# Broadcast rows loaded in the convolution, heads moved up by one half chunk, and a second reordering in the delta-rule stage

**Profiler page.** How to read it: one execution, slowest core, us unless ns; L and a number is a source line. 1 busy time by engine, 2 the same in 40 slices (tenths; PEclk the granted TensorE clock), 3 DMA queues, 4 the chain that set the end, 5 groups by cost and what they waited for, 6 DMA issues and landing times.

```text
span 1650.7 us, 21682 instructions
## 1 busy us (share of the span) xinstructions
PE 1563.1 (95%) x8686; PEld 1356.5 (82%) x8686; DVE 576.0 (35%) x1007; ACT 816.7 (49%) x1244; POOL 1169.0 (71%) x498
## 2 busy tenths in 40 slices
PE   5999989999799999999999998989999988999997
PEld 4888879999698889878878887977888877778886
DVE  3111017366875412331122586452113056421100
ACT  5444364375336445464454873235444465464443
POOL 5888868887557879388877873606887953278893
PEclk9999999999799999999999999999999989999998
DMA  6555545564544555265555542004555532155561
GB/s 218 187 190 194 192 154 182 176 211 149 173 142 149 188 170 199 85 212 189 178 166 191 190 154 77 1 26 140 190 191 192 192 127 78 52 179 178 185 201 48
DMA packets 71860, 259.79 MB, mean 157 GB/s; under 512 B 7984, under 2 KB 8784, under 8 KB 71504
## 3 DMA queue, kind: packets, MB, share of 16 engines
q1 hardware_dynamic: 68832, 249.59, 45.6%
q10 hardware_dynamic: 2928, 8.81, 1.5%
HBM read 257.29 MB, written 1.08 MB: 157 GB/s over the span
## 4 chain that ended last, share of the span: by engine, by line
PE 88%; ACT 5%; DVE 5%; issue 1%; DMA 1%; POOL 1%; ACTq 0%; DVEq 0%
PE bank L501 13%; PE bank L503 13%; PE bank L502 13%; PE bank L530 6%; PE bank L532 6%; PE bank L531 5%; PE bank L471 5%; PE bank L473 5%; PE bank L472 5%; PE bank L640 1%; PE bank L954 1%; PE bank L966 1%; ACT w_hi L1170 1%; PE bank L965 1%; PE bank L1083 1%
## 5 line engine op out<-in xcount | busy, mean ns | idle before, releaser
L414 POOL TENSOR_TENSOR w_lo<-raw,w_hi 128x1024 fp32r<-128x1024 f32 x474 | 1140.9, 2431 | 385.1 <-ACT w_hi L1170 384.6
L1170 ACT ACTIVATE w_hi<-raw 128x1024 fp32r<-128x1024 f32 x474 | 487.7, 1056 | 401.8 <-PE bank L503 183.2
L501 PE MATMUL bank<-w_hi,u_hi 128*128 128x512 f32 x880 | 350.4, 398 | 26.5 <-POOL w_lo L414 18.7
L503 PE MATMUL bank<-w_hi,u_lo 128*128 128x512 f32 x880 | 345.0, 392 | 0.0
L502 PE MATMUL bank<-w_lo,u_hi 128*128 128x512 f32 x880 | 344.6, 392 | 0.0
L501 PEld LDWEIGHTS bank<-w_hi,u_hi 128*128 128x128 f32 x880 | 166.5, 189 | 61.1 <-POOL w_lo L414 19.1
L471 PE MATMUL bank<-u_hi,w_hi 128*128 128x256 f32 x688 | 196.9, 286 | 1.7 <-DVE ones_at L2145 1.7
L503 PEld LDWEIGHTS bank<-w_hi,u_lo 128*128 128x128 f32 x880 | 166.3, 189 | 35.6
L472 PE MATMUL bank<-u_lo,w_hi 128*128 128x256 f32 x688 | 194.6, 283 | 0.0
L473 PE MATMUL bank<-u_hi,w_lo 128*128 128x256 f32 x688 | 194.6, 283 | 0.0
L502 PEld LDWEIGHTS bank<-w_lo,u_hi 128*128 128x128 f32 x880 | 166.7, 189 | 33.0
(11 more groups left out here) (397 smaller groups left out, 2120.7 us busy)
## 6 DMA issues: line engine op xcount, KB each, us to landing
raw<-in_w SPq DMA_DIRECT2D x474, 512.0 KB, 4.3
bc<-acs_scratch ACTq DMA_DIRECT2D x8, 512.0 KB, 4.4
mem_t<-in_mem ACTq DMA_DIRECT2D x2, 1024.0 KB, 7.0
xf<-in_x ACTq DMA_DIRECT2D x2, 512.0 KB, 8.4
out<-out_t SPq DMA_DIRECT2D x4, 256.0 KB, 2.8
lvl<-in_lvl ACTq DMA_DIRECT2D x1, 448.0 KB, 5.5
band<-in_band ACTq DMA_DIRECT2D x1, 256.0 KB, 4.9
tri<-in_tri ACTq DMA_DIRECT2D x1, 192.0 KB, 7.7
```

The source lines that it names most:

```text
L414: nc.gpsimd.tensor_tensor(w_lo[:, q % RAW, :], raw[:, q % RAW, :], w_hi[:, q % HI, :].bitcast(F32), ALU.subtract).then_inc(split_done, 1)
L501: mm(b[:], hi[:, kt, a], w_hi[:, q % HI:q % HI + 2, c], start=kt == 0, stop=False)
L503: m = mm(b[:], lo[:, kt, a], w_hi[:, q % HI:q % HI + 2, c], start=False, stop=kt == KT - 1)
L1170: fn(w_hi[:, q % HI, :], raw[:, q % RAW, :], ACT.Copy).then_inc(hi_made, 1)
```

**Old kernel.**

- time, median of 3 (lowest, highest): 1654.58 us (1654.01, 1656.13)
- profiled execution, its span: 1652.5 us, 1650.7 us
- TensorE busy: 1563.1 us (95%)
- VectorE, ScalarE, GpSimd busy: 576.0, 816.7, 1169.0 us
- mean granted TensorE clock: 0.981
- share of the chain that ended last on TensorE: 88%

**Computes.**

```
# block 1, state-space mixer (32 heads of 64, 4 groups)
xbc  = silu(conv(h @ w_xbc));  z = h @ w_z;  gate_b = h @ w_gate_b
acs  = cumsum(dt * a)                                  # one row per head
y    = (C B^T * exp(acs_t - acs_s) * tril) @ (x * dt) + d * x
y    = rms_norm(y * silu(z)) per group;  out = (y @ w_out_ssm) * sigmoid(gate_b)

# block 2, gated delta rule (6 heads of 128, 2 chunks of 128)
q, k = l2_normalize(silu(conv(...)));  kb = k * beta
decay = exp(gc_t - gc_s) * tril
lower = strict_tril(kb k^T * decay)
u, w  = solve(I + lower, [v * beta, kb * exp(gc)])
intra = (q k^T) * decay;  o = chunked recurrence over u, w, intra
```

**Patch.** In the state-space stage `bc` moves off the place of B and C, its first two loads are issued at step 9 of the convolution's side work, the first two `seg` stand ahead of the C B^T products on VectorE, each `y_heads` stands one half chunk sooner, and the last two half chunks of gate_b stand behind the last heads. In the delta-rule stage the mask product of the decay moves from VectorE to GpSimd; the selection matrix gets 128 rows, zero but for the wanted ones; the six q k products and the values' transposes and scaling move between the levels of the inverse, in banks of their own, the spread of the q norms between the k products; two half chunks of gz stand behind the six kb k products, a third behind the first transposes of the inverse; and the first matrices of the inverse are made in two halves.

```diff
-        bc = [place("bc", [P, 4, S], F32, WB + 16 + 4 * i) for i in range(2)]
+        bc = [place("bc", [P, 4, S], F32, HB + 30 + 4 * i) for i in range(2)]
-        pick = place("pick", [P, 6, P], F32, HB + 18)
+        pick = place("pick", [P, 12, P], F32, HB + 18)
-        gdec = place("gdec", [P, 6, 384], F32, HB + 24)
+        gdec = place("gdec", [P, 6, 384], F32, WB + 56)
+EXTRA = [("qn", 0), ("qn", 1), ("qn", 2), ("vb", 0), ..., ("vb", 3), ("at", 0), ..., ("at", 5)]
+EXTRA_AT = {lev: EXTRA[3 + 2 * i:5 + 2 * i] for i, lev in enumerate(LEVELS)}
 # GpSimd
-            lows(0, P0["z"] + 14)
+            lows(0, P0["z"] + 12)
...
-                lows(P0["z"] + 14 + 4 * g, P0["z"] + 18 + 4 * g)
-            lows(P0["z"] + 30, P0["wo0"])
+                lows(P0["z"] + 12 + 4 * g, P0["z"] + 16 + 4 * g)
+            lows(P0["z"] + 28, P0["wo0"])
+            for n in range(3):
+                pool.wait_ge(W["gexp"], n + 1)
+                nc.gpsimd.tensor_tensor(gdec[:, 2 * n:2 * n + 2, :], gdec[:, 2 * n:2 * n + 2, :],
+                                        tri[:].unsqueeze(1).to_broadcast([P, 2, 384]), ALU.mult).then_inc(W["gdecay"], 1)
 # TensorE, state-space stage
             half("z", 1, 0)
+            y_heads(0)
             half("z", 1, 1)
-            y_heads(0)
+            y_heads(1)
             half("z", 2, 0)
-            y_heads(1)
+            y_heads(2)
             half("z", 2, 1)
-            y_heads(2)
-            half("z", 3, 0)
             y_turn(0)
             y_heads(3)
+            half("z", 3, 0)
...
             y_turn(2)
             y_heads(7)
+            half("gate_b", 1, 0)
             half("gate_b", 1, 1)
+            y_turn(3)
 # TensorE, delta-rule stage
-                    m = mm(b[:, t, :], pick[p0:p0 + 6, 2 * n + t, :], rows_[p0:p0 + 6, :], start=True, stop=True)
+                    m = mm(b[:, t, :], pick[:, (0 if stage in ("gc", "qn") else 6) + 2 * n + t, :], rows_[:], start=True, stop=True)
+            def extra(kind, n):
+                e = EXTRA.index((kind, n))
+                b = bank[EXTRA_BANK[e]]
+                if e >= 3:
+                    pe.wait_ge(W["ex_free"], e - 1)
+                if kind == "qn":
+                    for t in range(2):
+                        m = mm(b[:, t, :], pick[:, 2 * n + t, :], lrow[:], start=True, stop=True)
+                elif kind == "vb":
+                    ...
+                else:
+                    pe.wait_ge(W["ex_free"], 3)
+                    mm(b[:, 0, :], qkv[:, 6 + n, 0:P], qkv[:, n, :], start=True, stop=True)
+                    m = mm(b[:, 1, 0:P], qkv[:, 6 + n, P:S], qkv[:, n, P:S], start=True, stop=True)
+                m.then_inc(W["ex_done"], 1)
             gate(0, 0)
             spread("kn", 1, lrow)
             spread("kn", 2, lrow)
-            spread("qn", 0, lrow)
+            for h in range(6):
+                if h == 2:
+                    for n in range(3):
+                        extra("qn", n)
+                b = start_unit(U0["la"] + h)
+                ...
+                mm(b[:, 0, :], qkv[:, 6 + h, 0:P], kb[:, h, :], start=True, stop=True)
+                mm(b[:, 1, 0:P], qkv[:, 6 + h, P:S], kb[:, h, P:S], start=True, stop=True).then_inc(unit_done, 1)
             gate(0, 1)
-            spread("qn", 1, lrow)
-            spread("qn", 2, lrow)
-            values(0)
             gate(1, 0)
-            values(1)
-            values(2)
-            values(3)
-            gate(1, 1)
-            for n in range(12):
-                ...
             for n in range(3):
+                if n == 1:
+                    gate(1, 1)
                 b = start_unit(U0["x0"] + n)
-                pe.wait_ge(W["lev_x"], 1)
+                pe.wait_ge(W["lev_x"], 2 if n else 1)
...
+                for kind, n in EXTRA_AT[lev]:
+                    ...
+                    extra(kind, n)
 # ScalarE
+                if j == 9:
+                    act.wait_ge(W["scratch"], 16)
+                    bc_load(0)
+                    bc_load(1)
             after(q0 + 1)
-            act.wait_ge(W["scratch"], 16)
-            act.wait_ge(unit_done, U0["cb"] + 4)
-            bc_load(0)
-            bc_load(1)
+            decays(0)
             act.wait_ge(unit_free, U0["xatt"])
             after(q0 + 3)
             evict("z", 0, z)
-            decays(0)
-            after(q0 + 5)
             decays(1)
-            after(q0 + 7)
-            evict("z", 1, z)
             decays(2)
 # VectorE
-            for hg in range(3):
-                seg(hg)
+            seg(0)
+            seg(1)
+            for g in range(4):
+                ...
+                v.tensor_tensor(cbm[:, g, :], flat(bank_of(u))[:, 0:384], tri[:], ALU.mult).then_inc(unit_free, 1)
+            seg(2)
             skip(0)
             swish(0)
...
+            v.memset(pick[:], 0.0).then_inc(W["pick_zero"], 1)
+            v.memset(lrow[:], 0.0).then_inc(W["pick_zero"], 1)
+            v.memset(brow[:], 0.0).then_inc(W["pick_zero"], 1)
...
-            v.tensor_tensor(iY[:], ident[:].unsqueeze(1).to_broadcast([P, GS, P]), iE[0][:], ALU.subtract).then_inc(W["lev_x"], 1)
+                v.tensor_tensor(iY[:, a, :], ident[:].unsqueeze(1).to_broadcast([P, 6, P]), iE[0][:, a, :], ALU.subtract).then_inc(W["lev_x"], 1)
```

More of the change, by code:

```diff
@@ L103 @@
 SMALL = [("cols", 1), ("xn", 8), ("cb", 4), ("xatt", 8), ("gfin", 2),
-         ("bacols", 1), ("gc", 3), ("kb", 3), ("kn", 3), ("qn", 3), ("vb", 4), ("la", 12), ("x0", 3)]
+         ("bacols", 1), ("gc", 3), ("kb", 3), ("kn", 3), ("la", 6), ("x0", 3)]
 SMALL += [(f"inv{b}", 3) for b in LEVELS]
@@ L113 @@
     _u += _n
+EXTRA = [("qn", 0), ("qn", 1), ("qn", 2), ("vb", 0), ("vb", 1), ("vb", 2), ("vb", 3), ("at", 0), ("at", 1), ("at", 2), ("at", 3),
+         ("at", 4), ("at", 5)]
+EXTRA_AT = {lev: EXTRA[3 + 2 * i:5 + 2 * i] for i, lev in enumerate(LEVELS)}
+EXTRA_BANK = [3, 4, 2] + [4 - i % 2 for i in range(10)]
 GAINS = ["ffn1_norm", "mix_norm", "mem_norm", "xattn_norm", "ffn2_norm", "ln_mem_2", "final_norm",
@@ L294, in build @@
                   "at_max", "at_row", "at_exp", "at_den", "at_p", "at_hi", "sink_up", "band_up", "at_rec", "rope_cs", "zeroed", "mem_heads", "s_step", "gl_sq", "gl_sum",
-                  "gl_root", "gl_rs", "picks", "g_step", "gseg", "gexp", "gdecay", "lev_e", "lev_p", "lev_q", "lev_x", "go_sq",
+                  "gl_root", "gl_rs", "picks", "pick_zero", "g_step", "gseg", "ex_done", "ex_free", "gexp", "gdecay", "lev_e", "lev_p", "lev_q", "lev_x", "go_sq",
                   "go_sum", "go_root", "go_rs", "go_hi", "rope_tab", "rope_sin", "rope_t", "gain_diag", "out_made",
@@ L521, in pair_stage, with acc_stage @@
                             between()
-            def acc_stage(name, ready, first=None, halfway=None, at=None, lead=0, between=None):
+            def acc_stage(name, ready, first=None, halfway=None, at=None, lead=0):
                 n = 2 * NUM[name]
@@ L534, in acc_stage @@
                 for q in range(lead):
-                    if q == 2:
-                        between()
                     pe.wait_ge(split_done, P0[name] + q + 1)
@@ L793, in _ @@
             half("z", 1, 0)
+            y_heads(0)
             half("z", 1, 1)
-            y_heads(0)
+            y_heads(1)
             half("z", 2, 0)
-            y_heads(1)
+            y_heads(2)
             half("z", 2, 1)
-            y_heads(2)
-            half("z", 3, 0)
             y_turn(0)
             y_heads(3)
+            half("z", 3, 0)
+            y_heads(4)
             half("z", 3, 1)
-            y_heads(4)
-            half("gate_b", 0, 0)
             y_turn(1)
             y_heads(5)
+            half("gate_b", 0, 0)
+            y_heads(6)
             half("gate_b", 0, 1)
-            y_heads(6)
-            half("gate_b", 1, 0)
             y_turn(2)
             y_heads(7)
+            half("gate_b", 1, 0)
             half("gate_b", 1, 1)
+            y_turn(3)
             def merged_turn(s):
@@ L824, in _ @@
             acc_stage("ssm_out", lambda q: pe.wait_ge(W["y_lo"], 8 if q >= 12 else 6), None, lambda: merged_turn(0),
-                      (8, lambda: mem_sum(0, sq_mem, bank[(G0["mem_k"] + 3) % 4])), 5, lambda: y_turn(3))
+                      (8, lambda: mem_sum(0, sq_mem, bank[(G0["mem_k"] + 3) % 4])), 4)
             row_stage("mem_k", mm_hi, mm_lo, lambda kt: pe.wait_ge(mem_lo, kt // 2 + 1), sub=(0, 1))
@@ L878, in spread @@
                 for t in range(2):
-                    p0 = 0 if stage in ("gc", "qn") else 32
-                    m = mm(b[:, t, :], pick[p0:p0 + 6, 2 * n + t, :], rows_[p0:p0 + 6, :], start=True, stop=True)
+                    m = mm(b[:, t, :], pick[:, (0 if stage in ("gc", "qn") else 6) + 2 * n + t, :], rows_[:], start=True, stop=True)
                 m.then_inc(unit_done, 1)
@@ L905, in gate @@
                 nat_piece("gz", j, h, bank[g % 4 if j < 2 else NB], u_hi, u_lo)
+            def extra(kind, n):
```

(116 more changed lines are left out.)

**Forecast.** TensorE, busy 95% of the span, was taken to set the time. From 1654.6 us, 10.5 for the first state-space heads and 9.5 for the inverse were subtracted, giving about 1634.5 us, range 1626 to 1643.

**Effect.** Change in run time: -0.34%.

| | before | after |
|---|---|---|
| time, median of 17 runs (lowest, highest) | 1654.95 us (1652.89, 1662.22) | 1650.39 us (1643.28, 1653.52) |
| ratio, 95% interval | | 0.9966 (0.9955 to 0.9976) |
| profiled execution, its span | 1652.5 us, 1650.7 us | 1653.17 us, 1651.3 us |
| start of the span to the head stage | 406.9 us | 405.1 us |
| head stage | 161.4 us | 165.4 us |

A forecast was written before the change was run, and what follows sets the result against it.

The forecast's parts named there:

- The rows wait for nothing when loaded in the convolution: Head stage: broadcast rows, which had landed at 419.3 us, wait for nothing if loaded in the convolution; VectorE free at about 409.6.
- TensorE comes for the first product at 425 us: Head stage: TensorE comes for the first decay product at 425 us, one half chunk sooner than the 430.2 of before.
- It waits 3 to 5 us, with a shorter dip: First state-space heads: TensorE likely waits 3 to 5 us in place of 11.6; about 10.5 us gained, at most 16.
- the 14 to 25 that the forecast had: Head stage: VectorE has some 14 us of undisturbed work, up to 25 disturbed, so the first decay product is ready between 424 and 434.
- The clock: Head stage: granted clock at 0.50 after the first idle stretch lost 4.5 us; a shorter dip gains 3.
- The 7.5 us of the inverse vanish and the dip with them: Before the inverse's first transposes: the 7.5 us wait and 2.7 us dip vanish, 128-partition reads may spare 1.5; about 10.5 gained.
- One us lost to added memsets and waits on GpSimd: Delta-rule stage: added memsets and waits on GpSimd cost one us of the about 10.5 gained there.
- The way to a slower kernel that the forecast named: Head groups: ScalarE makes weight halves late, disturbed VectorE chain gates every group; some 3 us per group of eight, 1660 us.

**Why the forecast of 1634.5 us was wrong.**

**The main cause.** The state-space half of the change was forecast to gain 10.5 us and costs 3: alone it took 1657.27 us against 1654.32 (ratio 1.0019, 1.0011 to 1.0028). Two subtractions moved ahead of the mask products on VectorE kept the banks of the C B^T products occupied, and TensorE stood for 8.2 us. The delta-rule half was forecast at 9.5 us and gave that: alone it took 1644.84 us (ratio 0.9938, 0.9925 to 0.9951). The whole change took 1650.39 us against 1654.95 (ratio 0.9966, 0.9955 to 0.9976).

**"The rows wait for nothing when loaded in the convolution": right.** VectorE's first subtraction started at 407.66 us in place of 419.29, straight behind the convolution. Counted from the start of the last taps that is 2.6 us in place of 12.4; the other 1.9 us lie ahead of the stage and are no effect of the change.

**"TensorE comes for the first product at 425 us": wrong, and this is the step that failed first.** The forecast counted the mask products as 2.5 us of VectorE work and missed that TensorE depends on them; TensorE came at 433.5 us. Four C B^T products use three banks, and the mask product frees a bank. The change put two subtractions, 11.4 us with GpSimd's interference (407.66 to 419.01), ahead of it. TensorE stood for 8.2 us ahead of the fourth product; the half chunk of z behind it came late; ScalarE's pass over z (`z<-bank`) came late with it; VectorE, doing its work in the order of the program, idled 5.90 us ahead of the gating with the first decay product next in line; and TensorE waited another 2.3 us. The sum of TensorE's waits in the stage was 12.1 us (8.2 + 2.3 + 1.1 + 0.5) where it had been 11.6. With only the fourth product moved to a free fourth bank, the 8.2 us vanished and the kernel took 1645.30 us (ratio 0.9943, 0.9931 to 0.9955, which just touches the interval of the whole change).

**"It waits 3 to 5 us, with a shorter dip": wrong by itself too.** With the bank free the first heads still waited 8.3 us, since VectorE needed 23.5 us from its first subtraction to the first product, at the high end of the 14 to 25 that the forecast had, and the stage took 161.4 us, exactly as before the change. Counted from the start of the last taps, the first product was ready 8.8 us sooner than before (26.1 in place of 34.9), but TensorE came for it 5.4 us sooner (17.9 in place of 23.3), so the wait shrank only from 11.6 to 8.3 us. With that product put ahead of the third subtraction and of the gating of z, the bank left as it was, the kernel took 1643.53 us (ratio 0.9937, 0.9924 to 0.9949). With both it took 1641.78 us (ratio 0.9933, 0.9920 to 0.9947): VectorE was then busy 3.9 to 4.0 of every 4 us from 406 to 438 us. TensorE waited 3.9 us at transposes farther on, for VectorE, which had there idled 3.41 us for ScalarE. So up to 438 us VectorE's own work sets the pace where the forecast took TensorE's for the limit; behind that the engines hold each other by their orders, and which of them would have to change is not shown. Even without either hold only 3.9 of the 10.5 us appeared in the trace (161.4 to 157.5), and in the measured time nothing clear of noise: 0.9933 with both against 0.9938 for the delta-rule half alone.

**The clock.** The forecast gave back 3 of the 4.5 us that the stretch at 0.50 had cost. In the changed kernel's head stage there were three stretches below full clock. In the first, at about 413.8 to 424.1 us, TensorE worked for 4.4 us; in the second, at 437.8 to 444.6, it worked all the time; the third lay in 500 to 506 us, whose mean clock was 0.79. By half of these times, 2.2, 3.4 and, with 480 to 500 us at 0.98, 1.7 us were lost, 7.3 in place of 4.4. Waits and clock together are 19.4 against 16.0 us, and the stage was longer by 4.0. The third stretch does not come in every trace: those of the state-space half alone and of the kernel with the fourth bank have a clock of 1.00 at 480 to 530 us.

**"The 7.5 us of the inverse vanish and the dip with them": right, but for the size of the sum.** The forecast's terms, 7.5, 2.7 and 1.5 us, add up to 11.7, of which it counted 10.5; 9.7 appeared in the trace. The wait fell to 0.8 us, a new one of 0.9 us came up ahead of the kb k products (for `qkv`), the clock stayed at 1.00 at 1020 to 1040 us, and the stretch up to the last level product took 89.7 us in place of 99.4. The clock of 0.78 where selection matmuls read six partitions became 1.00 with 128, but the order changed there as well, and the reads were not tried alone. Behind the inverse 1.2 us were lost again, with a clock of 0.67 in place of 0.73 at 1105 to 1115 us.

**"One us lost to added memsets and waits on GpSimd": not measured by itself, and wrong for the profiled execution.** The zeroing took 1.34 + 0.27 + 0.27 us on VectorE. That the half as a whole came out at the forecast 9.5 us is in part luck, as its terms did not add up to it. In the profiled execution the copy into the selection matrix, behind the zeroing, was held for 13.8 us and the convolution lost 7.0 us; with the two copies moved to ScalarE it lost 1.4. In the profiles of four other kernels that have the same copies on VectorE they took 2.0 and 2.7 us.

**The way to a slower kernel that the forecast named** was ScalarE making the weight halves late and VectorE's chain gating every head group. In the head stage of the changed kernel TensorE never waited for weight halves, and it stood still ahead of head groups twice, 2.3 and 1.1 us. With both holds away a trace of it showed: 0.7 us for weight halves, and the 3.41 us for which VectorE idled until ScalarE was through its order.

**What to carry to other kernels.**

When an operation is moved ahead in an engine's order, look at what the operations behind it release, banks and buffers as much as data: two subtractions put ahead of a 2.5 us mask product stopped TensorE for 8.2 us. An earlier load shortens the path only if its consumer is also first in line on its engine; here the reordering on VectorE brought the kernel from a ratio of 0.9966 to 0.9937, while the half of the change with the sooner load cost 3 us by itself (1.0019). When several parts change at once, time each alone: here one half gave all of the gain and the other, even mended, none that could be measured. Count the busy time of each helper engine in the very stretch that is to shrink, at the durations it has beside GpSimd: VectorE was full there, and its 35% of the whole span did not show it.

**What the runs showed of the hardware that was not expected.**

A VectorE operation between tensors in SBUF can be held beyond one GpSimd operation. A copy on six partitions lasted 13.8 us beside the end of a row of twelve GpSimd operations of 2.4 us each, and ended 0.5 us behind the last of them. It started at 931.3 us and the row ended at 944.74, so it let at least five go by. With the copies on ScalarE another operation on six partitions, of 0.40 us when GpSimd is idle, took 4.78 us and ended at 948.8 us, 0.3 us behind such a row (948.54). The two copies took 2.0 and 2.7 us in other profiles with the same neighbours, so the long hold does not come each time. The Trainium skill, page "SBUF — State Buffer", section "SBUF: two separate sides", states that GpSimd and a VectorE operation with two SBUF inputs or in a two-port mode share one port pair as an exclusive lock, which the first to start holds for its whole instruction. The single holds here agree with it: the subtraction of 1.22 us took 3.37, which is 2.15 us more and less than one GpSimd operation. The 13.8 and 4.78 us are longer than one holder's instruction. The mask products, which read a TensorE bank and one SBUF tensor, took 0.56 us each beside GpSimd (in the kernel before) and 0.55 with GpSimd idle.

The granted clock can fall when TensorE is at work again. After a wait of 2.3 us that ended at 435.8 us the clock went to 0.50 at about 437.8 us, with TensorE busy, and stayed there for 6.8 us; the state-space half alone had the same wait, up to 437.47 us, and a clock of 0.59 and 0.56 at 438 to 446 us. With the first decay product put ahead on VectorE the wait was gone and the clock stayed at 1.00 there. A short wait cost more by the clock (3.4 us) than by itself (2.3 us).
